# A weight stream in which two neighbouring row blocks come as one transfer of 1 MB

### Which function is being tuned?

```python
proj = x @ w_in                                   # (T, 2048) @ (2048, 10240)
u_a, gate_a, u_b, gate_b, m_a, m_b = split(proj)  # 1024, 1024, and 4 times 2048 columns
...
y_a = einsum('btgc,gcd->btgd', pooled - u_a, pool_w) * pool_scale * silu(gate_a)
xc = conv_b + sum(xb_ext[:, k:k + T] * conv_w[k] for k in range(4))
r, i = sigmoid(xcb @ lru_wa + lru_ba), sigmoid(xcb @ lru_wx + lru_bx)
log_a = (-8 * r) * softplus(-lru_L)
b = sqrt(-expm1(2 * log_a)) * (i * xc)
h = scan(a = exp(log_a), b)                       # along the sequence
y_b = h * silu(gate_b)
merged = sigmoid(m_a + b_merge[0]) * (y_a @ w_proj_a) + sigmoid(m_b + b_merge[1]) * (y_b @ w_proj_b)
y = layernorm(alpha * x + merged @ w_out)
```

### What does the change do?

On LONG cores two row blocks that follow each other in the weights (an even one and the next) and whose places in the ring are neighbours are fetched by one transfer of 1 MB, with 8192 bytes for each partition. Both places must be free when it is issued; a pair is made only where the second place comes free at most 3 uses after the first, at most one other block stands between the two, and the blocks are not among the first. The semaphore of the first place tells that both have landed. Other row blocks are fetched alone, as half of each 8192-byte row. `row_w` is laid in memory so that the two blocks of a pair interleave by partition, for the SHORT core too, which still fetches single blocks. The bias of the merge gates is counted by two semaphores in turn.

```diff
+TWO_WITHIN = 3
...
+        self.second = self.two_rows() if self.r.halves else {}
+        self.first_of = {k: j for j, k in self.second.items()}
         for j in range(n):
-            streamed[raw[j]] = self.raw_count[j] = streamed.get(raw[j], 0) + 1
+            if j in self.first_of:
+                self.raw_count[j] = self.raw_count[self.first_of[j]]
+            else:
+                streamed[raw[j]] = self.raw_count[j] = streamed.get(raw[j], 0) + 1
...
+    def two_rows(self):
+
+        on_x = lambda j: self.raw_before[j] is not None and self.blocks[self.raw_before[j]][0] == "x"
+        free = lambda j: 0 if self.raw_before[j] is None else self.last_use[self.done[self.raw_before[j]] - 1]
+        rows = [j for j, b in enumerate(self.blocks) if b[0] == "row" and j >= UB_PARTS + HEAD_X + HEAD_NEXT and not on_x(j)]
+        found = {}
+        for j, k in zip(rows, rows[1:]):
+            (*unit, h), (*other, g) = self.blocks[j], self.blocks[k]
+            beside = self.raw[k] == self.raw[j] + 1 and self.raw[k] != self.r.ring
+            if unit == other and h % 2 == 0 and g == h + 1 and beside and k <= j + 2 and free(k) <= free(j) + TWO_WITHIN:
+                found[j] = k
+        return found
+
+    def landing(self, j):
+
+        return self.raw[self.first_of.get(j, j)]
...
+def bias_landed(s, m):
+
+    return s.odd_bias_landed if m % 2 else s.even_bias_landed
...
+def two_raw_blocks(b, plan, j):
+
+    k = plan.raw[j] - plan.r.ring
+    return b.raw[:, plan.raw[j]:plan.raw[j] + 2, :] if k < 0 else b.tail_raw[:, k:k + 2, :]
...
+        if j in plan.first_of:
+            continue
+        if WARM_SLOT in (plan.raw[j], plan.raw[plan.second.get(j, j)]) and plan.raw_count[j] == 1:
...
+        if j in plan.second and plan.raw_before[plan.second[j]] is not None:
+            sp.wait_ge(s.block_used, plan.done[plan.raw_before[plan.second[j]]])
...
-            sp.dma_start(raw, io["row_w"][row_offset(*which)]).then_inc(landed[plan.raw[j]], 16)
+            pair, part = divmod(row_offset(*which), 2)
+            if j in plan.second:
+                sp.dma_start(two_raw_blocks(b, plan, j), io["row_w"][pair]).then_inc(landed[plan.raw[j]], 16)
+            else:
+                sp.dma_start(raw, io["row_w"][pair][:, part, :]).then_inc(landed[plan.raw[j]], 16)
...
-            pe.wait_ge(landed[plan.raw[j]], 16 * plan.raw_count[j])
+            pe.wait_ge(landed[plan.landing(j)], 16 * plan.raw_count[j])
...
-        "ub_w": tiles(u_b), "row_w": np.concatenate([panels(of_kind[k]) for k in ROW_BLOCKS if k != "pair"] + [wide(a["w_out"])]),
+        "ub_w": tiles(u_b), "row_w": np.concatenate([panels(of_kind[k]) for k in ROW_BLOCKS if k != "pair"] + [wide(a["w_out"])]).reshape(-1, 2, P, HALF).transpose(0, 2, 1, 3).copy(),
```

More of the change, by code:

```diff
@@ L544 @@
     "role_landed warm_zero warm table_loaded "
-    "small_landed params_landed ident_landed pool_landed states_landed keep_landed bias_landed norm_landed "
+    "small_landed params_landed ident_landed pool_landed states_landed keep_landed even_bias_landed odd_bias_landed norm_landed "
     "x_hi x_lo x_kept hi_ready dve_lo block_used small_hi small_lo "
@@ L610, in sync_program @@
             continue
-        if plan.raw[j] == WARM_SLOT and plan.raw_count[j] == 1:
+        if j in plan.first_of:
+            continue
+        if WARM_SLOT in (plan.raw[j], plan.raw[plan.second.get(j, j)]) and plan.raw_count[j] == 1:
             sp.wait_ge(s.warm, 1)
@@ L632, in sync_program @@
                     sp.wait_ge(s.row_val, plan.merge_units[m - 2] + 1)
-                sp.dma_start(b.bias[OWN:P, m % 2, :], io["b_merge"][m].partition_broadcast(P - OWN)).then_inc(s.bias_landed, 16)
+                sp.dma_start(b.bias[OWN:P, m % 2, :], io["b_merge"][m].partition_broadcast(P - OWN)).then_inc(bias_landed(s, m), 16)
     sp.wait_ge(s.pool_stored, 16 * r.pool_stores)
@@ L878, in split @@
         kind, *which = plan.blocks[j]
-        act.wait_ge(landed[plan.raw[j]], 16 * plan.raw_count[j])
+        act.wait_ge(landed[plan.landing(j)], 16 * plan.raw_count[j])
         raw = raw_block(b, plan, j)
@@ L1240, in sum_ @@
             m = plan.merge_units.index(u)
-            dve.wait_ge(s.bias_landed, 16 * (m + 1))
+            dve.wait_ge(bias_landed(s, m), 16 * (m // 2 + 1))
             dve.wait_ge(s.block_used, plan.done[j])
@@ L1444, in pool_program @@
         j = plan.at["block", "x", part]
-        pool.wait_ge(landed[plan.raw[j]], 16 * plan.raw_count[j])
+        pool.wait_ge(landed[plan.landing(j)], 16 * plan.raw_count[j])
         pool.tensor_copy(b.x_own[:, part * X_K:(part + 1) * X_K, :], x_block(raw_block(b, plan, j))[:, :, r.older:]).then_inc(s.x_kept, 1)
@@ L1625 @@
         own |= {f"{r.name}_{n}": np.ascontiguousarray(v) for n, v in mine.items()}
-        next_head = x[HEAD_X:HEAD_X + HEAD_NEXT] if r.older else shared["row_w"][[row_offset(*FIRST[0][:2], h) for h in range(HEAD_NEXT)]]
+        next_head = x[HEAD_X:HEAD_X + HEAD_NEXT] if r.older else [shared["row_w"][i // 2][:, i % 2] for i in range(row_offset(*FIRST[0][:2], 0), row_offset(*FIRST[0][:2], HEAD_NEXT))]
         first_ub = head(u_b) if r.halves else shared["ub_w"][:HEAD_BLOCKS]
```

### What did one profiled run look like?

How to read it: one execution, slowest core, us unless ns; L and a number is a source line. 1 busy time by engine, 2 the same in 40 slices (tenths; PEclk the granted TensorE clock), 3 DMA queues, 4 the chain that set the end, 5 groups by cost and what they waited for, 6 DMA issues and landing times.

```text
span 440.6 us, 5321 instructions; the slowest of 8 cores (438.3 to 440.6 us)
## 1 busy us (share of the span) xinstructions
PE 423.5 (96%) x1902; PEld 236.8 (54%) x1902; DVE 240.6 (55%) x361; ACT 181.3 (41%) x243; POOL 32.4 (7%) x64
## 2 busy tenths in 40 slices
PE   8999799999999999999999999999999999989982
PEld 4786337438556484655656474656563883324320
DVE  3668572663547537374646658656465355974004
ACT  4545442534145444425524554535434527513000
POOL 0230110100101000010101010101010011010000
PEclk9999899999999999999999999999999999999997
DMA  7999999799999999999999999999999999999981
GB/s 226 321 332 331 308 344 336 247 281 334 300 312 335 299 338 324 331 319 297 324 310 343 305 338 285 310 299 298 283 323 336 335 322 324 341 331 325 330 296 57
DMA packets 39797, 135.80 MB, mean 308 GB/s; under 512 B 4731, under 2 KB 6939, under 8 KB 39634
## 3 DMA queue, kind: packets, MB, share of 16 engines
q1 hardware_dynamic: 37074, 131.82, 92.7%
q10 hardware_dynamic: 2544, 3.33, 2.5%
q0 software_dynamic: 144, 0.23, 0.2%
HBM read 134.73 MB, written 0.62 MB: 307 GB/s over the span
## 4 chain that ended last, share of the span: by engine, by line
PE 80%; DMA 7%; DVE 4%; ACT 4%; issue 2%; SPq 1%; ACTq 1%; POOL 0%; DVEq 0%
PE ps L734 34%; PE ps L663 12%; PE ps L665 12%; PE ps L664 12%; DMA sb_long_tail_raw<-row_w 4%; DMA sb_all_raw<-long_x 3%; PE ps L756 2%; PE ps L675 2%; PE ps L676 2%; PE ps L677 2%; PE ps L852 1%; DVE sb_long_conv_x L1132 1%; PE ps L812 1%; DVE sb_long_conv_x_lo L1141 0%; DVE sb_long_val L1250 0%
## 5 line engine op out<-in xcount | busy, mean ns | idle before, releaser
L734 PE MATMUL ps<-sb_all_raw,sb_long_x_own 128*64 128x512 f32 x512 | 115.8, 600 | 0.0
L663 PE MATMUL ps<-sb_long_x_s,sb_long_hi 128*128 128x512 f32 x256 | 103.2, 403 | 1.5 <-DVE sb_long_lo L1083 1.3
L665 PE MATMUL ps<-sb_long_x_s,sb_long_lo 128*128 128x512 f32 x256 | 101.3, 396 | 0.0
L664 PE MATMUL ps<-sb_long_x_s,sb_long_hi 128*128 128x512 f32 x256 | 101.2, 395 | 0.0
L734 PEld LDWEIGHTS ps<-sb_all_raw,sb_long_x_own 128*64 128x64 f32 x512 | 36.8, 138 | 70.1 <-issue 69.7
L663 PEld LDWEIGHTS ps<-sb_long_x_s,sb_long_hi 128*128 128x128 f32 x256 | 48.1, 188 | 23.9 <-issue 7.3
L665 PEld LDWEIGHTS ps<-sb_long_x_s,sb_long_lo 128*128 128x128 f32 x256 | 48.1, 188 | 11.6
L664 PEld LDWEIGHTS ps<-sb_long_x_s,sb_long_hi 128*128 128x128 f32 x256 | 48.1, 188 | 10.9
L1083 DVE TENSOR_TENSOR sb_long_lo<-sb_all_raw,sb_long_hi 128x1024 fp32r<-128x1024 f32 x32 | 39.1, 1220 | 20.6 <-ACT sb_long_hi L887 20.6
L1148 DVE SCALAR_TENSOR_TENSOR sb_long_gx<-sb_long_i_tanh,sb_long_conv_x 128x512 f32<-128x512 f32 x16 | 11.1, 691 | 51.4 <-ACT sb_long_i_tanh L929 51.4
L887 ACT ACTIVATE sb_long_hi<-sb_all_raw 128x1024 fp32r<-128x1024 f32 x32 | 33.4, 1047 | 9.5 <-DMA sb_all_raw<-ub_head 6.0
(11 more groups left out here) (113 smaller groups left out, 417.1 us busy)
## 6 DMA issues: line engine op xcount, KB each, us to landing
sb_all_raw<-row_w SPq DMA_DIRECT2D x184, 512.0 KB, 12.3
sb_all_raw<-ub_w SPq DMA_DIRECT2D x28, 512.0 KB, 12.0
sb_long_tail_raw<-row_w SPq DMA_DIRECT2D x24, 512.0 KB, 17.0
sb_all_raw<-ub_head SPq DMA_DIRECT2D x4, 512.0 KB, 9.6
sb_all_raw<-long_x SPq DMA_DIRECT2D x4, 512.0 KB, 13.5
sb_long_small_raw<-lru_w ACTq DMA_DIRECT2D x15, 128.0 KB, 7.0
sb_all_raw<-x_head SPq DMA_DIRECT2D x2, 512.0 KB, 6.3
sb_all_raw<-next_head SPq DMA_DIRECT2D x2, 512.0 KB, 10.8
```

The lines of the kernel that those rows point to most:

```text
L663: pe.matmul(out, hi, b.x_s[:, k, 0:r.u], start=k == 0, stop=False)
L664: pe.matmul(out, hi, b.x_s[:, k, r.u:], start=False, stop=False)
L665: ins = pe.matmul(out, lo, b.x_s[:, k, 0:r.u], start=False, stop=k == DT - 1)
L734: ins = pe.matmul(out, x, w, start=begin, stop=end)
```

### How long did it take before?

| | before |
|---|---|
| time, median of 3 (lowest, highest) | 443.78 us (443.54, 458.6) |
| profiled execution, its own time | 442.41 us |
| its span (core 3, the slowest; cores 438.3 to 440.6) | 440.6 us |
| TensorE busy | 423.5 us, 96% |
| VectorE, ScalarE, GpSimd busy | 240.6, 181.3, 32.4 us |
| moved by the core's DMA engines | 135.80 MB, mean 308 GB/s |
| window 220 to 275 us: TensorE busy, DMA share, rate | 55.00 us, 0.99, 316 GB/s |
| window 376 to 385 us | 9.00 us, 0.99, 343 GB/s |
| window 418 to 424 us | 6.00 us, 1.01, 331 GB/s |
| window 424 to 431 us | 5.18 of 7 us, 0.59, 210 GB/s |
| row blocks into the ring and into the tail's places | 184 and 24 transfers of 512 KB |
| median from issue to landing, the same | 12.3 and 17.0 us |

### What was expected?

The prediction took TensorE to set the time, with transfers close behind and limiting only the end; -0.9 us for larger packets and +1.1 us for landing in pairs summed to +0.2 us, giving 443.9 us, range 441.0 to 447.5 us.

### Faster or slower?

Run time went up by 1.7%.

The change made the kernel slower. Over 18 executions of each on the same chips the ratio of the changed kernel to the one before is 1.0167, with a 95% interval of 1.0129 to 1.0206; that is about 7 us more, a time near 451 us. Whether it is over 2% is just left open by the interval.

The account below looks back on a forecast made before the run.

Parts of the forecast that it names:

- the 2% that was given a chance of 0.91: Whole kernel: time within 2% of before, chance 0.91; faster by over 2% had 0.03, slower by over 2% 0.06.
- a sum of +0.2 us: End of the kernel: -0.9 us for an earlier last landing plus 1.1 us for landing as a pair, taken as nothing.
- A faster transfer fills buffers sooner and pays only at the end.: Mid-kernel the transfer queue waits 195.0 us for buffers; TensorE waits for weights only 1.7 us, among the last blocks.
- The 1.7% for larger packets: Transfer-bound end, about 55 us: one 8 KB packet saves about 7 of 404 ns, so last landing 0.9 us sooner.
- The 1.1 us for landing in pairs: Kernel end: last two blocks land together, leaving 2.18 us of matmul behind the landing instead of 1.09 us.
- The rival that was named: Row bursts: pairs 2.7 us late stall TensorE in four bursts, about 454.6 us; slower by over 2% had chance 0.06.

### Why was the prediction wrong?

The prediction was no change, 443.9 us, in a range of 441.0 to 447.5 us; the change cost 1.67%, some 7 us, and its time near 451 us lies outside. The ratio is still within the 2% that was given a chance of 0.91, but that rested on a sum of +0.2 us for other cores and is no support for the reasoning.

**The main cause** is that core 7's own blocks now lie in memory in pieces 8192 bytes apart. Core 7 runs the SHORT program, which makes no pairs, but its weights were laid by pairs too. It fetches blocks of 128 rows of 4096 bytes that now start 8192 bytes apart, and its stream fell from 333 to 310 GB/s between 22 and 55 us and from 336 to 321 GB/s between 110 and 220 us, with its DMA engines as busy as before. It ended at 448.5 us instead of 439.8 us, last of the eight. With the layout changed and no pair anywhere it ended at 449.9 us; with its blocks laid as before beside LONG cores that fetched pairs, at 437.0 us. On another chip, where it had ended at 441.6 us, it took 459.7 us when it alone read from the new layout, the others unmoved, and 439.6 us when all cores read pieces 12288 bytes apart. The kernel's loss, 7 us, is less than core 7's, since a LONG core had mostly been the slowest.

**The step that failed.** The prediction weighed only the LONG cores and took core 7 to stay as it was. The diff says that the layout changed for all cores, and that SHORT reads half of each 8192-byte row, but the sum has no term for it: its cost was put at nothing without a reason, and measured at about 10 us on core 7. A row of the page before should have given pause: all eight cores ended within 2.3 us of each other, so a loss of more than that on any one of them shows in the time.

**"A faster transfer fills buffers sooner and pays only at the end."** In the middle of the kernel this held: on no LONG core did TensorE wait for weights before 400 us. But a slower stretch near the end was not made good. The 36 row blocks that do not pair are read with gaps too, and where 12 of them come close together the rate of one LONG core from 360 to 385 us was 274 GB/s instead of 323 and 338. That is 0.74 + 0.64 = 1.4 MB, 4 us at 334 GB/s, and the last landing came 3.5 us later, at 434.0 us. With the same pairs and single blocks from the old layout the rate there was 323 and 327 GB/s, and with the new layout and no pairs 302 and 320 GB/s, so the full fall needs both; why is not shown.

**The 1.7% for larger packets.** The row packets were to be halved; the 86 pairs took away 11,008 of 26,624, or 41%, as 36 of the 208 row blocks stayed single. The last landing was to come 0.9 us sooner and came 3.5 us later. The queue's busy time for each MB did not fall: 0.927 x 16 x 440.6 us / 131.82 MB = 49.6 us before, 0.920 x 16 x 445.1 / 131.81 = 49.7 us after. By the packet records of cores 0 to 3 a packet of 8192 bytes took 390 ns in the changed kernel, where two of 4096 bytes took 402 ns before and 399 ns with pairs of 4 KB rows, so the gain for each large packet, 2 to 3%, was there and even above the forecast. It was lost again in the packets of 4096 bytes that were left, of single row blocks and of u_b together: 215 ns each instead of 201. The page "DMA: Bandwidth & Descriptors" of the Trainium skill, section "Bandwidth", has the rate of transfers issued by GpSimd still rising from 64 KB to 1 MB and on. In this kernel, whose transfers SyncE issues, the queue was already full before, with a block landing 12 to 17 us after its issue, and 1 MB transfers of 4 KB rows made the time no shorter.

**The 1.1 us for landing in pairs.** The mechanism was right, and its size is what remains beside: with pairs of 4 KB rows from the old layout, thus pairing alone, the LONG cores rose from 439.2 to 441.3 us, 2.1 us. In the changed kernel 1.95 us of matmul stood after the last landing instead of 1.09 us, so 0.9 us of the forecast 1.1 us. What the forecast left out is that earlier pairs land late too: with pairs of 4 KB rows TensorE waited 2.0 us for the tail's blocks in the mean of the seven LONG cores, instead of 0.9 us before.

**The rival that was named,** late halves that stall TensorE in the bursts in the middle, did not come: all waits of TensorE for the stream on the LONG cores of the changed kernel, 6.2 us on the one read closest, lie after 400 us.

**The cause in the memory.** The page "DMA: Bandwidth & Descriptors" of the Trainium skill, section "Latency and other measured facts", reports that rows at a distance of a large power of two are copied more slowly, 164 GB/s at 2 MiB and 103 at 4 MiB against 207 at 512 KiB, and that 4 KiB of padding restore the rate; that lockstep streams of rows meet in the same part of the memory is an inference there. The trace agrees in kind only: here a distance of 8192 bytes, far below the 512 KiB that is near the full rate there, already took 4 to 7% of core 7's rate in the two stretches named above, and 12288 bytes, no power of two, took nothing (ratio 0.9994). The cause in the memory stays an inference here too.

**What stays open.** Why core 7 lost 18 us when it alone read from the new layout and 9 to 10 us when the others read from it too. The two were on different chips, but the kernel before differed between them by only 1.8 us on core 7. Rivalry for the memory, in which LONG cores that read well leave less to a core that reads badly, would fit; it was only argued. Nor was a kernel run in which only the size of the rows differs, and the bias semaphores were not changed alone.

### What carries over to other kernels?

A layout made for one reader is paid by every reader: when some cores, or some blocks, still fetch the single piece, price their new access first, and above all on the core that has no gain from the change. Where blocks must interleave, try three pieces or lay single blocks apart before giving up: here three cost nothing where two did. And where eight cores end within half a per cent, read each core's rate after a change, as the slowest page alone shows only one.

### What did the runs show of the hardware?

- With its row blocks read as 128 rows of 4096 bytes, 8192 bytes apart, core 7's stream ran at 300 to 322 GB/s from 22 to 55 and from 110 to 220 us, where whole blocks gave 333 to 342 GB/s, with a DMA share of 0.99 to 1.01 in both.
- On a LONG core the stretch from 360 to 385 us, with 12 such blocks, ran at 274 GB/s beside pairs of 8 KB rows, at 302 and 320 GB/s with the same layout and no pairs, and at 323 and 327 GB/s with pairs from the old layout.
- Packets of 8192 bytes took 390 ns each on cores 0 to 3, two of 4096 bytes 402 ns before.
- The same rows 12288 bytes apart came at 329 and 333 GB/s, and the kernel's time did not change (0.9994, 0.9967 to 1.0021).
- The DMA share does not show the loss: 0.99 at 306 GB/s and 1.00 at 340 GB/s. The rate beside it has to be read.
- Core 7 was hurt more when the others read well (459.7 us) than when they read from the new layout too (449.9 us), and core 6 kept to 438 us in both the changed kernel and the one with gaps on core 7 alone, but took 442.9 us where every core read with gaps and none fetched pairs.
